# Sparse attention: score segments of up to 512 keys, and four banks for the turned probabilities

### What does this kernel compute?

```python
s = jnp.einsum('bqghd,bgqld->bghql', qc, kg).astype(jnp.float32) * scale
dist = (t[:, None] - tok).astype(jnp.float32)[:, :, None]
p_sel = masked_softmax(s - sl * dist, (tok <= t[:, None])[:, :, None])
o_sel = jnp.einsum('bghql,bgqld->bqghd', p_sel.astype(dt), vg)
...
s = jnp.einsum('bqghd,bkgd->bghqk', qc, kwc).astype(jnp.float32) * scale
valid = (d_i >= 0) & (d_i < WINDOW) & (kpos[None, :] >= 0)
p_win = masked_softmax(s - sl * d_i.astype(jnp.float32), valid)
o_win = jnp.einsum('bghqk,bkgd->bqghd', p_win.astype(dt), vwc)
return gc[..., 0:1] * o_cmp + gc[..., 1:2] * o_sel + gc[..., 2:3] * o_win
```

### Which lines change?

A segment holds at most 512 keys (4 blocks) instead of 1024, and a tile's row is cut into as few parts of nearly equal width as that allows; the row of the window, up to 5 blocks, is cut as well (5 becomes 2 and 3). Each `pq[g]` is one PSUM bank instead of two, and `pt` has four banks instead of two, so that a turn waits for the copy of the flat four earlier. The constants by which the plan places segments in cycles are unchanged.

```diff
+SEG = 512
...
+        cuts_w = [None, None]
         for j in range(2):
             n = 2 * p + j + 1
-            cuts = [0, n] if n <= 8 else [0, (n + 1) // 2, n]
+            parts = -(-n // (SEG // P))
+            cuts = [n * k // parts for k in range(parts + 1)]
             segs += [(u, "S", j, a, b - a, c) for c, (a, b) in enumerate(zip(cuts, cuts[1:]))]
-        segs += [(u, "W", j, lo[j], 2 * p + j + 1 - lo[j], 0) for j in range(2)]
+            wide = 2 * p + j + 1 - lo[j]
+            parts = -(-wide // (SEG // P))
+            cuts_w[j] = [lo[j] + wide * k // parts for k in range(parts + 1)]
+        segs += [(u, "W", j, a, b - a, c) for j in range(2) for c, (a, b) in enumerate(zip(cuts_w[j], cuts_w[j][1:]))]
...
-        RING = 4
-        seg_max = sb("seg_max", [P, RING, 2, 2, GROUPS, 2])
+        RING, TURNS = 4, 4
+        seg_max = sb("seg_max", [P, RING, 2, 2, GROUPS, 4])
...
-        pq = [ctx.enter_context(nc.psum_tensor(f"b_pq{g}", [P, 1024], fp32)) for g in range(GROUPS)]
-        pt = [ctx.enter_context(nc.psum_tensor(f"b_pt{k}", [P, 512], fp32)) for k in range(2)]
+        pq = [ctx.enter_context(nc.psum_tensor(f"b_pq{g}", [P, SEG], fp32)) for g in range(GROUPS)]
+        pt = [ctx.enter_context(nc.psum_tensor(f"b_pt{k}", [P, 512], fp32)) for k in range(TURNS)]
...
-                if f >= 2:
-                    copied(pe, f - 2)
+                if f >= TURNS:
+                    copied(pe, f - TURNS)
...
-                    to = slot(u, branch, j)[:, g, 0:nb * P]
+                    lo = max(0, t - WINDOW // P) * P
+                    to = slot(u, branch, j)[:, g, k0 * P - lo:(k0 + nb) * P - lo]
```

More of the change, by code:

```diff
@@ L1162, in turn @@
                         for j in range(2):
-                            mm = nc.tensor.transpose(pt[f % 2][:, (2 * k + j) * P:(2 * k + j + 1) * P],
+                            mm = nc.tensor.transpose(pt[f % TURNS][:, (2 * k + j) * P:(2 * k + j + 1) * P],
                                                      rate[:, u % 2, k, j].rearrange("p g e -> p (g e)"), s.ident[:])
@@ L1169, in turn @@
                             at = g * len(tiles) * P + tiles.index(j) * P
-                            mm = nc.tensor.transpose(pt[f % 2][:, at:at + P],
+                            mm = nc.tensor.transpose(pt[f % TURNS][:, at:at + P],
                                                      slot(u, kind, j)[:, g, (kb - lo) * P:(kb - lo + 1) * P], s.ident[:])
@@ L1215, in copy @@
                         act.wait_ge(out_done, u - 1)
-                    nc.scalar.activation(scales[:, u % 2, :], pt[f % 2][:, :], ACT.Copy).then_inc(act_copied, 1)
+                    nc.scalar.activation(scales[:, u % 2, :], pt[f % TURNS][:, :], ACT.Copy).then_inc(act_copied, 1)
                 else:
@@ L1221, in copy @@
                         act.wait_ge(used, used_after[reuse[-1]])
-                    nc.scalar.activation(probT[:, f % 4, 0:w], pt[f % 2][:, 0:w], ACT.Copy).then_inc(act_copied, 1)
+                    nc.scalar.activation(probT[:, f % 4, 0:w], pt[f % TURNS][:, 0:w], ACT.Copy).then_inc(act_copied, 1)
             for c in range(-2, final):
@@ L1277, in copy @@
                     dve.wait_ge(used, used_after[reuse[-1]])
-                nc.vector.tensor_copy(probT[:, f % 4, 0:w], pt[f % 2][:, 0:w]).then_inc(dve_copied, 1)
+                nc.vector.tensor_copy(probT[:, f % 4, 0:w], pt[f % TURNS][:, 0:w]).then_inc(dve_copied, 1)
             def output(u):
```

### What did one profiled run look like?

One profiled execution on the slowest core, in us unless ns is written; L12 is line 12 of the kernel. 1 busy time (PEld: TensorE's weight loads), 2 busy tenths in 40 slices (PEclk: granted clock), 3 DMA queues, 4 the chain that ended last, 5 costly groups with the idle time before them and its releaser, 6 DMA issues. The chain is left out here.

```text
span 3204.8 us, 35841 instructions
## 1 busy us (share of the span) xinstructions
PE 2879.2 (90%) x12766; PEld 1662.6 (52%) x12767; DVE 1435.2 (45%) x3064; ACT 942.9 (29%) x1854; POOL 594.2 (19%) x578
## 2 busy tenths in 40 slices
PE   8999999999996699999989989999699799679980
PEld 4644444444445455666645556666444355357660
DVE  6621221221214856666666668788311222342227
ACT  0001000000003545555555446666211022113322
POOL 2111101101101510212130220000311333111116
PEclk9999999999997889999999989999899999779995
DMA  3211211211118101011020021100644344455848
GB/s 128 80 70 69 69 61 67 69 61 67 69 49 296 40 19 58 11 37 67 26 75 19 17 86 40 31 11 1 253 153 158 108 142 151 159 191 210 340 161 317
DMA packets 126059, 323.54 MB, mean 101 GB/s; under 512 B 13264, under 2 KB 53840, under 8 KB 117968
## 3 DMA queue, kind: packets, MB, share of 16 engines
q1 hardware_dynamic: 105888, 248.61, 22.0%
q0 software_dynamic: 13824, 50.34, 4.8%
q10 hardware_dynamic: 6192, 22.55, 1.7%
HBM read 206.43 MB, written 115.02 MB: 100 GB/s over the span
## 5 line engine op out<-in xcount | busy, mean ns | idle before, releaser
L389 PE MATMUL p_ps<-token_sums,p_ws 128*128 128x512 f32 x768 | 340.1, 592 | 0.0
L389 PEld LDWEIGHTS p_ps<-token_sums,p_ws 128*128 128x128 f32 x768 | 145.8, 190 | 183.8 <-issue 183.2
L417 DVE TENSOR_TENSOR p_kept<-p_ps,p_kept 128x512 f32<-128x512 f32 x96 | 66.4, 692 | 384.4 <-PE p_ps L389 384.4
L389 PE MATMUL p_ps<-xnT,p_w 128*128 128x512 f32 x512 | 232.0, 596 | 5.7 <-PEq L60 5.7
L1183 PE MATMUL b_po<-b_probT,vsw 128*64 128x256 f32 (+1 forms) x1824 | 232.4, 373 | 0.0
L1255 DVE CUSTOM_DVE_ANT_0 b_prob_s<-b_pq,b_sel 128x640 f32<-128x640 f32 (+5 forms) x192 | 168.7, 911 | 128.8 <-PE b_pq L1147 121.6
L399 ACT ACTIVATE p_kept<-p_ps 128x512 f32<-128x512 f32 x32 | 19.1, 597 | 667.4 <-PE p_ps L389 667.4
L1410 PE MATMUL d_pq<-d_keys,d_q 64*128 64x512 f32 (+3 forms) x640 | 185.6, 578 | 17.4 <-DMA d_keys<-projT 10.2
L1519 DVE CUSTOM_DVE_ANT_0 d_prob<-d_pq,d_bias 128x1024 f32<-128x1024 f32 (+6 forms) x192 | 168.1, 910 | 72.5 <-PE d_pq L1410 69.8
L417 DVE TENSOR_TENSOR p_stage<-p_ps,p_kept 128x512 f32<-128x512 f32 x128 | 88.2, 689 | 240.6 <-PE p_ps L389 240.6
L1207 ACT ACTIVATE b_prob_s<-b_prob_s,b_neg 128x1152 f32<-128x1152 f32 (+15 forms) x128 | 152.7, 1194 | 126.4 <-DVE b_neg L1263 126.2
(11 more groups left out here) (302 smaller groups left out, 4705.2 us busy)
## 6 DMA issues: line engine op xcount, KB each, us to landing
projT<-p_stage SPq DMA_DIRECT2D x128, 256.0 KB, 2.4
y<-e_y ACTq DMA_DIRECT2D x43, 512.0 KB, 4.2
p_w<-in_wt SPq DMA_DIRECT2D x16, 1024.0 KB, 5.4
gates_T<-projT SPq DMA_DIRECT2D x16, 1024.0 KB, 10.3
wgu<-in_w_gu SPq DMA_DIRECT2D x4, 4096.0 KB, 15.5
y<-m_zeros POOLq DMA_DIRECT2D x20, 512.0 KB, 11.8
p_xin<-in_x SPq DMA_DIRECT2D x16, 512.0 KB, 3.6
mergedT<-m_stage SPq DMA_DIRECT2D x8, 1024.0 KB, 11.8
```

What stands on the lines that cost most here:

```text
L389: mm = nc.tensor.matmul(ps[n % 8][:], weights[:, k, :], moving[:, k, :], start=(k == 0), stop=(k == HK - 1))
L417: nc.vector.tensor_tensor(out, bank[i], other, ALU.add).then_inc(summed, 1)
```

### How fast was the old version?

| what | value |
| --- | --- |
| median of 3 executions | 3207.64 us (3207.03 to 3209.47) |
| time of the profiled execution | 3206.64 us |
| span of the profiled execution | 3204.8 us |
| the stage (1125 to 1850 us) | 725.00 us |
| busy in the stage: TensorE | 697.85 us |
| busy in the stage: VectorE | 448.33 us |
| busy in the stage: ScalarE | 378.03 us |
| busy in the stage: GpSimd | 137.04 us |
| granted clock, 1200 to 1600 us | 1.00 |

### Did it help?

New time over old: 1.0278, so slower.

| | median us | executions |
| --- | --- | --- |
| before | 3208.45 | 4 (3207.03 to 3209.47) |
| with the change | 3297.52 | 4 (3295.20 to 3298.82) |

The ratio is 1.0278, with a 95% interval of 1.0265 to 1.0291: the change costs 89.1 us. The medians of before differ by a microsecond or so from table to table here, because each comparison has its own runs of the kernel before.

A forecast was written before the change was run, and what follows sets the result against it. TensorE was taken to bound the stage. From 3207.6 us, +80 for segment pairs waiting on one score buffer and -20 for copy waits removed gave 3268 us; the forecast was 3265 us, range 3195 to 3325.

The forecast's parts named there:

- the step that the prediction rested on: In the stage, each group keeps one score buffer, so a cycle's second segment waits until VectorE has scaled the first: +80 us.
- Paced by TensorE: TensorE sets the pace of the stage, busy 698 of 725 us against VectorE's 448; its waits decide the change's effect.
- The price of a pair: Two segments due in one cycle cost 1.0 us extra TensorE time; 48 window pairs and some 35 more, about +80 us.
- The copies that VectorE makes in between: Between a pair's two segments, VectorE sometimes makes a copy as well as the scalings; no separate size given.
- The turn banks: Four banks remove nearly all the turns' waits for copies (39.4 us before weight loads, 8.7 before matmuls): 20 us gained.
- VectorE's fixed part: Each VectorE operation on a segment costs about 158 ns at zero width; 224 more cost some 35 us, which VectorE has room for.

### Why was the prediction right, and where it was off?

**The main cause.** Cutting the scores into segments of at most 512 keys, while each group keeps one score buffer, makes TensorE stand still between two segments of one cycle until VectorE has scaled the first. Its weight loads waited 135.0 us for that instead of 36.7. This is the step that the prediction rested on, and it held. With a second score buffer for each group, and the same segments, the kernel took 3178.25 us instead of 3299.61 (both with two banks for the turned probabilities); with the second segment only moved behind the values, it took 3233.09 instead of 3297.52. Both leave the number of segments as it is, so it is the waiting, not the number, that costs. The place shows it too: with one score buffer for each group the cycles of the plan took 113.7 us longer than with two, and 114.0 us of that stand in the 86 cycles with two segments.

**Paced by TensorE.** The prediction argued from TensorE, busy for 698 of the stage's 725 us. This held: with two score buffers VectorE executes as many operations as in the change, is busy for 454 us against 448 in the kernel before, and the time even fell 29.7 us below the kernel before.

**The price of a pair: a term that was sized too small.** Forecast were 83 pairs of segments in one cycle at 1.0 us of extra TensorE time each, about +80 us. The plans have 78 more segments that follow another in their cycle (98 instead of 20), and the cut with the two turn banks of before cost 91.7 us, so 1.18 us each on average. In the traces, at the upper clock, a pair of 256 and 384 keys holds TensorE for 2.51 us (median of 39) with one score buffer and for 1.28 us (median of 41) with two: 1.23 us. A pair of 384 and 384 keys costs 1.39 us (2.88 for 1.49) and one of 512 and 512 costs 1.66 us (3.58 for 1.92). So the price grows with the width of the pieces. The average of 1.18 is lower because the kernel before had waits in such cycles too: there a segment of 8 blocks held TensorE for 2.25 us (median of 15), and its two halves with two buffers for 1.92 us. How much comes back this way over the stage was not summed up. The copies that VectorE makes in between, which the prediction named as happening sometimes, are not the reason: in the 27 pairs of 256 and 384 keys without one the median was 2.52 us, in the 12 with one 2.51 us; in the wider pairs one added 0.11 to 0.14 us.

Of the 1.23 us, 0.79 are the later start of the second piece (1.33 us after the first, for 0.54 with two buffers). The other 0.44 are lost in the second piece itself. The two groups wait each for its own buffer, and VectorE frees the second group's some 0.35 us after the first's. Four matmuls of 384 columns that find both buffers free take 0.92 us, in pairs that begin 0.01 us apart; as the second piece they begin at 0, 0.34, 0.43 and 0.77 us and take 1.25 us. Such four matmuls with both buffers free are here:

```profile
1513.13 0.92 PE L1155 MATMUL b_pq<-kw,b_q 64*128 64x384 f32 x4
```

The count of the pairs came out close partly by luck: I took all 48 window rows of 5 blocks and 35 cuts of selected rows, and the plan has 42 and 36 such later parts in the cycle of the part before, 3 of the 36 already in the kernel before.

**The turn banks: the step that failed.** The prediction said that with four banks for the turned probabilities nearly all of the 39.4 us of waits for copies would go, and counted 20 us for it, more than the 8.7 us that it had read ahead of the matmuls and without a reason for that size. Nearly all went (4.4 us are left), but against the same segments with two turn banks (3299.61 us) the whole change was only 2.1 us faster, within the spread. The waits stood ahead of weight loads, which overlap matmuls. From two turn banks to four, with the segments cut in both, the turns' weight loads waited 22 us less for VectorE's copies (26.6 to 4.4), but 12 us more are written down to "issue" (60.5 to 72.3), and ahead of the turns' matmuls only 6.5 us of such waits were there to be lost. The smaller number, the one ahead of the matmuls (8.7 us in the kernel before), was the better bound of what could be had. The values' weight loads waited for copies as long in both, 20.8 and 21.7 us, so the wait did not simply move on to them. Where else the 22 us went stays open, and so does what four banks would be worth where the scores are not cut.

**VectorE's fixed part.** I forecast some 35 us of extra VectorE work for 224 more operations. The scalings' own durations did grow by 35 us (269 to 304, summed). I had not counted that each also carries an 83 ns read of its maximum, 19 us more, nor that the plan would move 28 copies to ScalarE (253 to 225 on VectorE, 203 to 231 on ScalarE), 17 us less. Busy time shows only 17 us more (448 to 465), as it counts overlapping operations once: a read begins before its scaling has ended. None of it mattered, as VectorE has room.

**The sum.** 3265 us was forecast, 3297.52 measured, in the range of 3195 to 3325. The terms added up to 3268 us; of the 30 us from there, 18 are the turn banks that gave 2 instead of 20, and 12 the segments at 92 instead of 80. Both errors went towards a longer time, and the range was wide enough to hold them.

The Trainium skill, Perfetto Trace Analysis, section Optimizing Scalar/DVE Operations, says that where VectorE is not saturated but causes bubbles on other engines, "breaking up instructions may allow work to be completed sooner". The runs here show both sides: broken up with one score buffer for each group the kernel lost 91.7 us, broken up with two it gained 29.7 us. How much of the 29.7 us is owed to the second buffer alone is open, as no run has it with the wide segments.

### What carries over to other kernels?

Smaller pieces through a single buffer turn one hand-over into several, and the engine that works in order pays for each; give the freed memory to the buffer whose reader is waited for before cutting, or put other work between two pieces. A plan that fills its cycles by volume could also limit how many pieces of one cycle pass through the same buffer; no run here tried that. When a wait is to be removed, look at how much of it stands ahead of the matmuls: 22 us of waits taken from weight loads were worth 2 us here.

### What did the runs show of the hardware?

One wait of a few microseconds costs again after it has ended, through the clock. With the change, TensorE waited 4.09 us for the first maxima of a new pair of tiles, which VectorE could take only when GpSimd had masked the distances (VectorE's own wait was 5.05 us), and came back to a granted clock of 0.50, its lower level of 1.2 GHz. VectorE's operation, the timeline of TensorE there, and the stretches around it (columns as in the first table of stretches):

```profile
1739.80 0.56 DVE L1264 CUSTOM_DVE_ANT_0 b_prob_s<-b_pq,b_sel 128x384 f32<-128x384 f32 x1 [5.05 <-POOL b_sel L889]
```

```profile
1735.41 0.92 PE L1155 MATMUL b_pq<-ks,b_q 64*128 64x384 f32 x4
1740.42 2.55 PE L1155 MATMUL b_pq<-ks,b_q 64*128 64x512 f32 x4 [4.09 <-DVE b_seg_max L1264]
1743.28 2.68 PE L1155 MATMUL b_pq<-ks,b_q 64*128 64x512 f32 x4 [0.31 <-DVE b_seg_max L1264]
...
1754.12 1.13 PE L1155 MATMUL b_pq<-ks,b_q 64*128 64x512 f32 x4
```

```profile
1730.00:1740.00 10.00, 6.33 (x47) 3.81 (x46) 4.45 (x12) 3.19 (x8) 10.00 (x4) 1.00 0.00 0
1740.00:1750.00 10.00, 8.90 (x14) 3.84 (x16) 4.94 (x17) 0.00 (x0) 2.31 (x4) 0.50 0.09 26
1750.00:1760.00 10.00, 9.21 (x45) 4.24 (x43) 3.93 (x12) 5.59 (x8) 0.00 (x0) 0.82 0.00 0
```

The four matmuls of a segment of 512 keys took 2.68 us there and 1.13 us a little later, at the upper level. Not all of that is the clock: one of these matmuls took 1.22 us there and 0.69 us later, and in the 2.68 us the second group's matmuls also begin 0.61 us behind the first's, because they wait for their own buffer. The Trainium skill, TensorE: Matmul & The Clock Gate, section HAM oscillation, tells of the same pattern with a wait for a DMA, a pause that sends the clock to half rate so that the work behind it runs slow; this trace agrees, with 0.50 behind a wait of 4.09 us for VectorE.

Over the stage this adds up to a visible part. Taking one minus the granted clock times the length of each stretch, the kernel before loses 13 us of full clock from 1125 to 1800 us (0.85 in the first 75 us, 0.98 in one later 100), the change 23 us (0.81, 0.98, 0.93), the change with the second segment behind the values 24 us (0.83, 0.98, 0.93, 0.98), and the kernel with two score buffers 9 us (0.95, 0.98, 0.97). So at most some 10 of the change's 89 us are clock, and as many of the 25 us that were left with the second segment behind the values. This is an estimate from rounded clocks, and no run changed the clock by itself.
